# Two thirds of a conditioning projection: scaled and summed on GpSimd, with one TensorE group a part

## The chip, the cores and the metric

The kernel runs on one core of one Trainium2 chip. The metric is device time in microseconds (us) of that core, median of three runs; lower is better.

## The reference, cut to what matters

One layer of a decoder block for 256 tokens of width 1024. A conditioning vector `c` of 1024 numbers gives, through one projection with a 1024 x 6144 matrix, six vectors of 1024 (shift, scale and gate for each of two halves of the layer):

```python
c_act = jax.nn.silu(c)
mod = (c_act @ ada_w[layer] + ada_b[layer])[:, None, :]
sh1, sc1, gt1, sh2, sc2, gt2 = jnp.split(mod, 6, axis=-1)
n = rms_norm(h, norm1_g[layer]) * (1.0 + sc1) + sh1
mix = token_mixer(n, w_in[layer], ...)           # attention, mLSTM, merge
h = h + (1.0 + gt1) * mix
n = rms_norm(h, norm2_g[layer]) * (1.0 + sc2) + sh2
h = h + (1.0 + gt2) * moe_ffn(n, ...)            # 4 of 32 experts a token
out = rms_norm(h, final_g)
```

`ada_w` is 24 MB in float32. The first third of its columns (part 0: `sh1`, `sc1`) is needed before the large projection `w_in`; parts 1 (`gt1`, `sh2`) and 2 (`sc2`, `gt2`) are needed only after the token mixers.

## The kernel before

Everything is float32. All weights up to the experts stream through a ring of 12 slots in SBUF, each 128 partitions x 2048 columns (1 MB). An order written out by hand, `sched`, is walked by each engine, which does its own share of each item; `order` is the list of those items that bring weights, and SyncE (SP) walks it and issues one load an item (L529 for a chunk of `ada_w`, L539 for a block of `w_in`). A load waits until the item that had the slot 12 places earlier has freed it (`owners_before`, `freed`), and the queue is in order, so a load that waits holds all behind it.

Part 0 of the conditioning takes eight chunks (`("ada", 0, k)`, 128 rows of `ada_w` x 2048 columns each) near the start. Parts 1 and 2 are spread over the wide stage, a loop of 16 rounds (i = 0 to 15): each has one block of `w_in` (`project`, L687 or L693, 32 matmuls), pieces of the mixers, and one chunk `("ada", p, k)`. For a chunk TensorE issues four matmuls (`ada`, L743), which run in four column groups of the array: the weights are `crep[:, k, :]`, the activated `c` of the chunk's 128 rows repeated in 32 columns, the moving side is 512 columns of the chunk. All eight chunks of a part add into one PSUM bank. `("mod", p)`, after rounds 7 and 15, is DVE's alone: it adds the bank to the bias (L1551) and signals `mod_done`. Matmuls in float32 have two records each.

What surrounds the chunks in the first rounds matters here. After round 0's projection TensorE computes the gates (`gates`, L815 and L818) and DVE works on them (L1581 to L1594, small operations each waiting for the one before, with ScalarE between). In rounds 0 to 3 DVE also runs a causal convolution over the projected block (`conv`, L1607 twice and L1610 six times, then L1620). In round 1 it computes the hidden layer of the compressed keys (L1628 to L1635), for which TensorE waits before `cmp_keys` (L832), in round 2 after the projection and before chunk k = 2. DVE copies the result (L1638, L1639); after the chunk TensorE computes `cmp_scores` (L846), which waits for the copies. DVE subtracts the maximum from these scores (L1648, `cmp_sub`), and TensorE waits for that before the first head's scores (`head_scores(0)`, L863, round 3). DVE finishes the compressed part (L1650 to L1654) and then runs the last convolution and the head's softmax (L1660, ScalarE L1388, L1666, L1667, L1671 twice, `probs_done`), for which TensorE waits before `head_turn(0)` (L875, round 4). From round 4 on there is no convolution.

GpSimd (POOL) makes constants and masks at the start, starts a few small loads at 31 us, then waits for `merged_done` (L656) at the end of the mixers.

After the wide stage come the up-projections, the output product, the second norm and the router, and then the experts: 384 loads of 1 MB (L510), each consumed in turn by L1126 and L1197.

Of the kernel before, what the change touches and what calls it, by code (L numbers as in the profile page):

```python
# [5 lines left out]
ALU = mybir.AluOpType  # L6
# [7 lines left out]
P = 128  # L14


def hybrid_block(nc, x, c, ada_w, ada_b, norm1_g, w_in, pe_k, pe_v, cw1_k, cw2_k, cw1_v, cw2_v,
# [4 lines left out]
    TT, KD = T // P, D // P  # L22
# [82 lines left out]
    loads, order, at_, per_slot = {}, [], first, [0] * RING  # L105
# [16 lines left out]
    with ExitStack() as ctx:  # L122
        def sb(name, shape, dt=F32):
            return ctx.enter_context(nc.sbuf_tensor(name, shape, dt))
# [4 lines left out]
        def sem(name):  # L129
            return ctx.enter_context(nc.semaphore(name))  # L130
# [15 lines left out]
        small = sb("small", [P, 276])  # L146
        crep = sb("crep", [P, KD, 32])
        wgate = sb("wgate", [P, KD, 32])

# [2 lines left out]
        ring = stage[:, 0:(RING + EXTRA) * RW].rearrange("p (s n) -> p s n", n=RW)  # L154
# [120 lines left out]
        ccol, g1col, g2col = (cols[:, i * KD:(i + 1) * KD] for i in range(3))  # L275
# [21 lines left out]
        OB = [psum("OB0"), psum("OB1")]  # L297
# [7 lines left out]
        arrived_odd = {i: sem(f"arrived_odd{i}") for i in range(EXTRA)}  # L305
        ring_free = sem("ring_free")
        ada_chunk = sem("ada_chunk")
        mix_chunk = sem("mix_chunk")
        mix_tile0 = sem("mix_tile0")
        x_in = sem("x_in")  # L310
# [3 lines left out]
        params_done = sem("params_done")  # L314
# [20 lines left out]
        crep_done = sem("crep_done")  # L335
        mod_done = sem("mod_done")
# [99 lines left out]
        freed, n_proj, n_ada = {}, 0, 0  # L436
        for item in order:
            if item[0] == "proj":
                n_proj += 1
                freed[item] = (proj_done, n_proj)  # L440
            elif item[0] == "ada":
                n_ada += 1
                freed[item] = (ada_chunk, n_ada)
            elif item[0] == "compress":
                freed[item] = (hid_done, item[1] + 1)
            elif item[0] == "up":
                freed[item] = (up_done, 4 * (item[1] + 1))
            else:
                freed[item] = (mix_chunk, item[1] + 1)
        owner = {}  # L450
        for item in order:
            s, n, at_, _ = loads[item]
# [14 lines left out]
        def arrive(eng, item):  # L467
            s, _, _, count = loads[item]
            eng.wait_ge(arrived[s], count)
# [124 lines left out]
        def _(pool):  # L594
# [20 lines left out]
            for j in range(4):  # L615
                ins = pool.memset(sel0[32 * j:32 * j + 1, :], 1.0)
# [35 lines left out]
            with nc.allow_non_contiguous_dma(reason="gate columns"):  # L652
                pool.dma_start(wgate[:, :, 0:24], w_in[:, C_NG:C_NG + 24].rearrange("(k p) n -> p k n", p=P)).then_inc(gate_w_in, 16)
                pool.dma_start(wgate[:, :, 24:32], w_in[:, C_IF:C_IF + 8].rearrange("(k p) n -> p k n", p=P)).then_inc(gate_w_in, 16)

            pool.wait_ge(merged_done, 1)  # L656
            pool.iota(iota_f[:, 0:NBLK, :], pattern=[[SLOTS, NBLK], [1, SLOTS]], base=0, channel_multiplier=0,
                      allow_small_or_imprecise_dtypes=True).then_inc(iota_made, 1)
# [14 lines left out]
        def _(pe):  # L673
            mm, tr = pe.matmul, pe.transpose
# [54 lines left out]

            def ada(item):  # L730
                _, p, k = item
                if p == 0 and k == 0:
                    pe.wait_ge(crep_done, 1)
                if p == 1 and k == 0:

                    pe.wait_ge(params_done, 1)
                if p == 2 and k == 0:

                    pe.wait_ge(mod_done, 2)
                arrive(pe, item)  # L740
                bank = OB[min(p, 1)]
                for j in range(4):
                    last = mm(bank[32 * j:32 * j + 32, :], crep[:, k, :],  # L743
                              ring[:, loads[item][0], j * 512:(j + 1) * 512],
                              start=(k == 0), stop=(k == KD - 1), tile_position=(0, 32 * j), skip_group_check=True)
                last.then_inc(ada_chunk, 1)

            def spread(bank, p, j):
# [283 lines left out]
            for item in sched:  # L1032
                kind = item[0]
                if kind == "small":
                    small_rows()
                elif kind == "params":
                    params()
                elif kind == "ada":
                    ada(item)
                elif kind == "mod_cols":  # L1040
                    mod_cols(item[1])
                elif kind == "turn":
                    turn_n()
                elif kind == "proj":
                    project(item)
                elif kind == "gate_sums":
                    gate_sums()
                elif kind == "gates":
                    gates()
                elif kind == "compress":  # L1050
                    compress(item)
                elif kind == "cmp_fold":
                    cmp_fold()
                elif kind == "gate_cols":
                    gate_cols()
                elif kind == "cmp_keys":
                    cmp_keys()
                elif kind == "cmp_scores":
                    cmp_scores()
                elif kind == "head_scores":  # L1060
                    head_scores(item[1])
                elif kind == "head_turn":
                    head_turn(item[1])
                elif kind == "head_out":
                    head_out(item[1])
                elif kind == "ml_scores":
                    ml_scores(item[1])
                elif kind == "ml_out":
                    ml_out(item[1])
                elif kind == "ml_turn":  # L1070
                    ml_turn()
                elif kind == "up":
                    up(item)
                elif kind == "gate_rows":
                    gate_rows(item[1])
                elif kind == "mix":
                    arrive(pe, item)
                    if item[1] == 0:
                        pe.wait_ge(merged_done, 1)
                    mix(item[1], 0)  # L1080
                elif kind == "mix_tile":
                    for i in range(2 * item[2], 2 * item[2] + 2):
                        mix(i, 1)
                elif kind == "second_norm":
                    second_norm(item[1])
                elif kind == "logits":
                    logits(item[1])
                elif kind == "router":
                    router()
# [152 lines left out]
            with pe.Fori(0, NE // 2) as pair:  # L1242
                for j in range(2):
                    cnt, before = tokens_and_blocks(pe, pair * 2 + j)
# [213 lines left out]
        def _(dve):  # L1458
# [16 lines left out]
            for item in sched:  # L1475
                kind = item[0]
# [18 lines left out]
                elif kind == "norm":  # L1495
                    dve.wait_ge(ssq_done[0], 1)
                    root(var_done[0], std_done[0], 1, ssq, std, rstd, D)
                    for s in range(TT):
                        ins = ts_(ntok[:, s, :], xres[:, s, :], rstd[:, s:s + 1], None, ALU.mult)
                    ins.then_inc(ntok_done, 1)  # L1500
                elif kind == "second_norm":
# [6 lines left out]
                    for half in range(2):  # L1508
                        ins = tt_(ntok[:, s, half * HD:(half + 1) * HD], (OB, PJ)[s][half][:, :],
                                  rg1[:, half * HD:(half + 1) * HD], ALU.mult)  # L1510
# [13 lines left out]
                elif kind == "mod_cols":  # L1524
# [7 lines left out]
                    if i == 0:  # L1532
                        dve.wait_ge(cols_done, 1)
                        for q in (1, 3):
                            dve.wait_ge(nT_copied[1], q // 2 + 1)
                            for k in (2 * q, 2 * q + 1):
                                ins = ts_(nT[:, k, :], nT[:, k, :], scol[:, 0, k:k + 1], bcol[:, 0, k:k + 1], ALU.mult, ALU.add)  # L1537
# [7 lines left out]
                    dve.wait_ge(rows_used, 1)  # L1545
                elif kind == "mod":
                    p = item[1]
                    dve.wait_ge(ada_chunk, KD * (p + 1))
                    if p == 0:
                        dve.wait_ge(adab_in, 16 * 4)  # L1550
                    tt_(modrow[:, p, :], modrow[:, p, :], OB[min(p, 1)][:, :], ALU.add).then_inc(mod_done, 1)  # L1551
# [337 lines left out]
```

## Time and profile before

| | |
|---|---|
| median of 3 runs | 1346.53 us (1345.15 to 1348.01) |
| profiled execution, its own time | 1346.62 us |
| its span | 1344.6 us |
| mean granted TensorE clock | 0.925 of 2.4 GHz |
| TensorE busy | 1132.5 us, 84% of the span |
| DVE busy | 318.2 us, 24% |
| ScalarE busy | 194.0 us, 14% |
| GpSimd busy | 16.3 us, 1% |
| DMA, mean over the span | 346 GB/s |

The share of TensorE is a mean over stages with different limits: in the wide stage it is busy throughout, and in most of the expert stage it waits for weights, while DMA moves 418 GB/s. A row of a timeline has the start (us from the span's start), the length, the engine, the line of the kernel, the operation, what it writes and reads, and how many instructions are merged in the row; brackets hold the idle time before it and what ended it.

### The profile page before, as it was taken

What the parts mean: (1) busy time and instruction counts of PE and PEld (TensorE: products, weight loads), DVE (VectorE), ACT (ScalarE), POOL (GpSimd) and SP (SyncE); (2) the same over time, 40 slices, a digit from 0 to 9 for tenths busy, and PEclk for the clock granted to TensorE, in tenths of its full rate; (3) what the DMA queues carried; (4) which work ended last, traced back from release to release, by engine and by line L of the source; (5) the groups of instructions that cost most, each with busy time, mean ns of one, the idle gap of its engine ahead of it and who ended that gap; (6) DMA issues with size and microseconds to landing.
All of it is one profiled execution on the core that took longest, in us unless ns stands there. A gap on an engine that the chain in (4) does not pass through costs nothing.

```text
span 1344.6 us, 18996 instructions
## 1 busy us (share of the span) xinstructions
PE 1132.5 (84%) x6216; PEld 458.1 (34%) x6217; DVE 318.2 (24%) x726; ACT 194.0 (14%) x361; POOL 16.3 (1%) x45
## 2 busy tenths in 40 slices
PE   4999999999799999999877776767787787777895
PEld 1887676774233333333211111111221221112231
DVE  1135221242322113222112211211112212111134
ACT  1122221101111111111111111111111111111112
POOL 3000000000000000000000000000000000000000
PEclk9999999999699999999988878887988898889898
DMA  9996444536299999699999999999999999999993
GB/s 344 294 381 200 157 156 157 184 123 214 109 368 417 418 417 374 250 386 418 418 417 417 417 418 418 418 418 418 418 417 417 417 418 418 418 417 418 417 382 142
DMA packets 108208, 464.89 MB, mean 346 GB/s; under 512 B 15700, under 2 KB 35288, under 8 KB 72344
## 3 DMA queue, kind: packets, MB, share of 16 engines
q1 hardware_dynamic: 107128, 462.49, 86.9%
q0 software_dynamic: 576, 1.26, 0.4%
q10 hardware_dynamic: 480, 0.79, 0.2%
q8 instruction: 17, 0.28, 0.1%
q14 instruction: 7, 0.06, 0.0%
HBM read 463.47 MB, written 1.05 MB: 345 GB/s over the span
## 4 chain that ended last, share of the span: by engine, by line
PE 49%; DMA 26%; SPq 20%; issue 2%; DVE 2%; ACT 1%; DVEq 0%; ACTq 0%
DMA stage<-in_exp_w_dram 24%; SPq L510 19%; PE SC L1126 9%; PE PJ L687 9%; PE PJ L1197 7%; PE PJ L1098 3%; PE PJ L693 3%; PE PJ L945 2%; PE SC L1135 2%; DMA stage<-in_ada_w_dram 2%; PE PT L1143 2%; PE OB L1143 1%; PE OB L743 1%; PE SC L863 1%; PE PJ L1106 1%
## 5 line engine op out<-in xcount | busy, mean ns | idle before, releaser
L1126 PE MATMUL SC<-stage 128*32 128x512 f32 (+1 forms) x2240 | 417.9, 701 | 160.2 <-DMA stage<-in_exp_w_dram 121.1
L1126 PEld LDWEIGHTS SC<-stage 128*32 128x32 f32 (+1 forms) x2240 | 96.2, 126 | 472.8 <-DMA stage<-in_exp_w_dram 302.1
L1197 PE MATMUL PJ<-stage 128*32 128x512 f32 (+1 forms) x1120 | 169.8, 596 | 0.8 <-DMA stage<-in_exp_w_dram 0.8
L1836 DVE TENSOR_SCALAR stage<-SC 128x512 f32<-128x512 f32 x35 | 24.2, 692 | 524.1 <-PE SC L1126 524.1
L687 PE MATMUL PJ<-nT,stage 128*128 128x256 f32 x512 | 116.0, 386 | 2.2 <-DVE nT L1537 2.2
L687 PEld LDWEIGHTS PJ<-nT,stage 128*128 128x128 f32 x512 | 97.3, 192 | 24.0 <-issue 11.0
L1440 ACT ACTIVATE stage<-stage 128x512 f32<-128x512 f32 x35 | 22.0, 630 | 485.3 <-DVE stage L1836 485.3
L1197 PEld LDWEIGHTS PJ<-stage 128*32 128x32 f32 (+1 forms) x1120 | 47.6, 119 | 120.6 <-issue 113.0
L1098 PE MATMUL PJ<-ntok,stage 128*64 128x512 f32 x288 | 77.9, 664 | 4.3 <-DVE stage L1795 4.3
L1445 ACT ACTIVATE stage<-PJ 128x512 f32<-128x512 f32 x35 | 20.9, 597 | 230.1 <-PE PJ L1197 230.1
L1795 DVE TENSOR_SCALAR stage<-stage 128x64 f32 x72 | 15.0, 251 | 164.0 <-issue 164.0
L1440 ACT ACT_TABLE_LOAD x35 | 44.9, 1283 | 55.0 <-issue 55.0
L1098 PEld LDWEIGHTS PJ<-ntok,stage 128*64 128x64 f32 x288 | 21.8, 154 | 64.2 <-issue 64.2
L1843 DVE COPY stage<-PJ 128x512 f32<-128x512 f32 x35 | 24.2, 691 | 68.3 <-PE PJ L1226 68.3
L1143 PE MATMUL PT<-stage 64*128 64x512 f32 x140 | 39.5, 641 | 0.7 <-ACT stage L1445 0.7
L1135 PE MATMUL SC<-stage 32*32 32x512 f32 (+1 forms) x288 | 39.4, 617 | 0.0
L743 PE MATMUL OB<-stage,crep 128*32 128x512 f32 x192 | 28.8, 679 | 11.1 <-DMA stage<-in_ada_w_dram 9.8
L693 PE MATMUL PJ<-stage,nT 128*128 128x256 f32 (+1 forms) x192 | 36.2, 347 | 0.0
L1143 PE MATMUL OB<-stage 64*128 64x512 f32 x140 | 35.9, 589 | 0.0
L693 PEld LDWEIGHTS PJ<-stage,nT 128*128 128x128 f32 x192 | 31.5, 191 | 6.6 <-issue 3.4
L945 PE MATMUL PJ<-stage 128*128 128x256 f32 x128 | 28.4, 381 | 1.7 <-issue 1.7
L945 PEld LDWEIGHTS PJ<-stage 128*128 128x128 f32 x128 | 24.1, 190 | 6.3 <-issue 2.8
(324 smaller groups left out, 738.4 us busy)
## 6 DMA issues: line engine op xcount, KB each, us to landing
stage<-in_exp_w_dram SPq DMA_DIRECT2D x384, 1024.0 KB, 20.7
stage<-in_ada_w_dram SPq DMA_DIRECT2D x24, 1024.0 KB, 10.3
stage<-in_w_in_dram SPq DMA_DIRECT2D x19, 1024.0 KB, 9.6
stage<-in_w_out_dram SPq DMA_DIRECT2D x4, 1024.0 KB, 4.8
stage<-in_w_in_dram SPq DMA_DIRECT2D x8, 256.0 KB, 5.2
stage<-in_w_up_nsa_dram SPq DMA_DIRECT2D x1, 2048.0 KB, 7.8
stage<-in_w_up_ml_dram SPq DMA_DIRECT2D x1, 2048.0 KB, 7.7
xres<-in_x_dram SPq DMA_DIRECT2D x1, 1024.0 KB, 16.0
```

Source lines behind the costliest of these rows:

```text
L510: sp.dma_start(dst, src).then_inc(arrival(odd, ch), 16)
L687: last = mm(bank[:, col:col + T], w[:, k, n0:n0 + P], nT[:, k, :], start=(k == 0), stop=(k == KD - 1), skip_group_check=True)
L693: last = mm(bank[:, col:col + n], nT[:, k, s * P:(s + 1) * P], w[:, k, n0:n0 + n], start=(k == 0), stop=(k == KD - 1), skip_group_check=True)
L743: last = mm(bank[32 * j:32 * j + 32, :], crep[:, k, :], ring[:, loads[item][0], j * 512:(j + 1) * 512], start=(k == 0), stop=(k == KD - 1) ...
L945: last = mm(PJ[q % 2][:, i * T:(i + 1) * T], w[:, k, (2 * q + i) * P:(2 * q + i + 1) * P], src[:, k, :], start=(k == 0), stop=(k == 3), sk ...
L1098: last = mm(XB[64 * half:64 * half + 64, :], onehot[:, s, :], ntok[:, s, half * HD:(half + 1) * HD], start=(s == 0), stop=(s == TT - 1), t ...
L1126: last = mm(out_, lhs[:, 0:n], quarter(rows, q), tile_position=(0, col), skip_group_check=True, **flags)
L1135: last = mm(out_, sel_e[group, 0:n], b1all[group, :].rearrange("p (g n) -> p g n", g=2), start=True, stop=False, tile_position=(32 * q, co ...
L1143: last = mm(ACC[s][half][:, :], GT[64 * half:64 * half + 64, s * P:(s + 1) * P], ysb[64 * half:64 * half + 64, :], start=False, stop=False ...
L1197: last = mm(XB[r0:r0 + n, :], lhs, weights(ch, (k % 2) * D + half * HD, (k % 2) * D + (half + 1) * HD), start=first, stop=final, tile_posi ...
L1440: A(sgm, glu, ACT.Sigmoid, scale=ALPHA).then_inc(sig_glu, 1)
L1836: ts_(two(glu), HH[:, :, 0:HD // 2], LIMIT, None, ALU.min).then_inc(glu_min, 1)
```

## The change

Parts 1 and 2 of the conditioning leave TensorE but for their last step. For every chunk, GpSimd multiplies the slot in place by the activated `c`, one scalar a partition (four instructions of 512 columns), and then adds the previous chunk's slot, which holds the sum so far (four more, except for k = 0). After k = 7 the slot holds 128 x 2048 partial sums, and TensorE adds them over the partitions with one group of four matmuls whose weights are ones (`ada_over_partitions`), at the place of `("mod", p)`. A slot of chunk k is freed when the sum of chunk k + 1 is made (`ada_summed`), that of k = 7 by the TensorE group. `before` in the added code is the previous chunk's slot.

```diff
+        ones32 = sb("ones32", [P, 32])
...
             elif item[0] == "ada":
-                n_ada += 1
-                freed[item] = (ada_chunk, n_ada)
+                _, p, k = item
+                n_ada += p == 0
+                if p == 0:
+                    freed[item] = (ada_chunk, n_ada)
+                elif k < KD - 1:
+                    freed[item] = (ada_summed, KD * (p - 1) + k + 2)
+                else:
+                    freed[item] = (ada_chunk, KD + p)
...
+            pool.memset(ones32[:], 1.0).then_inc(ones32_made, 1)
+            pool.wait_ge(crep_done, 1)
+            for p in (1, 2):
+                for k in range(KD):
+                    arrive(pool, ("ada", p, k))
+                    parts = [slice(512 * q, 512 * q + 512) for q in range(4)]
+                    chunk, before = ring[:, loads[("ada", p, k)][0], :], ring[:, loads[("ada", p, max(k - 1, 0))][0], :]
+                    for part in parts:
+                        ins = pool.tensor_scalar(chunk[:, part], chunk[:, part], ccol[:, k:k + 1], None, ALU.mult)
+                    ins.then_inc(ada_scaled if k else ada_summed, 1)
+                    if k:
+                        pool.wait_ge(ada_scaled, (KD - 1) * (p - 1) + k)
+                        pool.wait_ge(ada_summed, KD * (p - 1) + k)
+                        for part in parts:
+                            ins = pool.tensor_tensor(chunk[:, part], chunk[:, part], before[:, part], ALU.add)
+                        ins.then_inc(ada_summed, 1)
             pool.wait_ge(merged_done, 1)
...
             def ada(item):
                 _, p, k = item
-                if p == 0 and k == 0:
+                if p:
+                    return
+                if k == 0:
                     pe.wait_ge(crep_done, 1)
-                if p == 1 and k == 0:
-                    pe.wait_ge(params_done, 1)
-                if p == 2 and k == 0:
-                    pe.wait_ge(mod_done, 2)
                 arrive(pe, item)
-                bank = OB[min(p, 1)]
                 for j in range(4):
-                    last = mm(bank[32 * j:32 * j + 32, :], crep[:, k, :],
+                    last = mm(OB[0][32 * j:32 * j + 32, :], crep[:, k, :],
                               ring[:, loads[item][0], j * 512:(j + 1) * 512],
                               start=(k == 0), stop=(k == KD - 1), tile_position=(0, 32 * j), skip_group_check=True)
+                last.then_inc(ada_chunk, 1)
+
+            def ada_over_partitions(p):
+                if p == 1:
+                    pe.wait_ge(params_done, 1)
+                    pe.wait_ge(ones32_made, 1)
+                else:
+                    pe.wait_ge(mod_done, 2)
+                pe.wait_ge(ada_summed, KD * p)
+                for j in range(4):
+                    last = mm(OB[1][32 * j:32 * j + 32, :], ones32[:, :],
+                              ring[:, loads[("ada", p, KD - 1)][0], j * 512:(j + 1) * 512],
+                              start=True, stop=True, tile_position=(0, 32 * j), skip_group_check=True)
                 last.then_inc(ada_chunk, 1)
...
+                elif kind == "mod" and item[1]:
+                    ada_over_partitions(item[1])
...
                 elif kind == "mod":
                     p = item[1]
-                    dve.wait_ge(ada_chunk, KD * (p + 1))
+                    dve.wait_ge(ada_chunk, KD + p)
```

## Rows read from the trace of the kernel before

**Rows 1.** The page's first part: busy time of each engine.
```profile
PE 1132.5 (84%) x6216; PEld 458.1 (34%) x6217; DVE 318.2 (24%) x726; ACT 194.0 (14%) x361; POOL 16.3 (1%) x45
```

**Rows 2.** Windows: stretch, length, engines' busy time, clock, DMA share, GB/s.
```profile
83.00:180.00 97.00, 97.00 (x556) 71.16 (x547) 41.29 (x111) 24.86 (x77) 0.00 (x0) 1.00 0.65 215
180.00:266.00 86.00, 86.00 (x442) 61.94 (x444) 15.69 (x51) 15.05 (x48) 0.00 (x0) 1.00 0.47 160
...
630.00:1270.00 640.00, 491.83 (x2760) 122.46 (x2762) 124.37 (x257) 74.70 (x107) 0.00 (x0) 0.87 1.02 418
```

**Rows 3.** Windows of L743 alone, wide stage: PE and PEld busy time.
```profile
83.00:180.00 97.00, 8.73 (x64) 1.49 (x64) 1.00 0.65 215
180.00:268.00 88.00, 8.53 (x64) 1.26 (x64) 1.00 0.48 162
```

**Rows 4.** Timeline of all engines, rounds 6 and 7.
```profile
153.43 1.06 PE L743 MATMUL OB<-stage,crep 128*32 128x512 f32 x8
...
154.43 7.17 PE L693 MATMUL PJ<-stage,nT 128*128 128x256 f32 x32
...
156.96 1.03 DVE L1671 TENSOR_TENSOR stage<-stage,small 128x256 f32<-128x256 f32 x2
...
163.55 0.55 PE L875 MATMUL PT<-ident,stage 128*128 128x128 f32 x3
```

**Rows 5.** Timeline of DVE, rounds 0 to 4.
```profile
82.54 0.47 DVE L1581 TENSOR_SCALAR stage<-SC,stage 4x256 f32<-4x256 f32 x1 [33.39 <-PE SC L818]
...
94.16 2.71 DVE L1610 SCALAR_TENSOR_TENSOR stage<-stage 128x256 f32<-128x256 f32 x6
...
98.49 0.22 DVE L1635 TENSOR_TENSOR stage<-stage 128x60 f32<-128x60 f32 x1
...
101.62 0.27 DVE L1639 COPY stage<-PT 15x128 f32<-15x128 f32 x1
...
107.53 0.41 DVE L1648 TENSOR_TENSOR stage<-stage,small 128x240 f32<-128x240 f32 x1
...
109.78 0.41 DVE L1654 TENSOR_TENSOR stage<-stage,small 128x240 f32<-128x240 f32 x1
112.00 0.73 DVE L1607 TENSOR_SCALAR stage<-stage 128x256 f32<-128x256 f32 x2 [1.81 <-ACT stage L1337]
...
120.21 1.03 DVE L1671 TENSOR_TENSOR stage<-stage,small 128x256 f32<-128x256 f32 x2
```

**Rows 6.** Timeline of PE, rounds 2 to 4.
```profile
100.85 0.30 PE L832 MATMUL PT<-stage 128*128 128x30 f32 x2
...
102.27 0.28 PE L846 MATMUL OB<-stage 64*128 64x15 f32 x1
...
104.16 7.17 PE L687 MATMUL PJ<-nT,stage 128*128 128x256 f32 x32
111.26 0.49 PE L863 MATMUL SC<-stage 64*128 64x128 f32 x2
...
113.99 1.07 PE L743 MATMUL OB<-stage,crep 128*32 128x512 f32 x8
...
122.00 0.49 PE L875 MATMUL PT<-ident,stage 128*128 128x128 f32 x3
```

**Rows 7.** Groups of instructions of POOL by line: count, busy us, mean ns.
```profile
L635 POOL TENSOR_SCALAR_AFFINE_SELECT sel<-sel 4x512 f32<-4x512 f32 x1 | 0.6, 628 | 0.1
...
L628 POOL TENSOR_SCALAR_AFFINE_SELECT tmaskb<-tmaskb 128x128 bf16<-128x128 bf16 x1 | 0.3, 319 | 0.1
...
L625 POOL TENSOR_SCALAR_AFFINE_SELECT cmaskb<-cmaskb 128x128 bf16<-128x128 bf16 x1 | 0.3, 287 | 0.1
```

**Rows 8.** Line L529 between 50 and 100 us: the loads of chunks 1,0 to 1,7.
```profile
L529 SPq DMA_DIRECT2D stage<-in_ada_w_dram x8: 340/3523/4867, 55.0 to 94.0; - x8
...
DMA to landing us min/median/max: 10.0/12.7/14.7
```

**Rows 9.** Timeline of PE, the first projection of all, after a pause.
```profile
36.39 8.83 PE L687 MATMUL PJ<-nT,stage 128*128 128x256 f32 x32 [2.19 <-DVE nT L1537]
```

More of the change, by code:

```diff
@@ L307, in hybrid_block @@
         ada_chunk = sem("ada_chunk")
+        ada_summed = sem("ada_summed")
+        ada_scaled = sem("ada_scaled")
+        ones32_made = sem("ones32_made")
         mix_chunk = sem("mix_chunk")
```

## The prediction

> **What bounds the kernel now.** I read the page first: TensorE is busy 84% of the span, GpSimd 1% [rows 1]. That mean hides two stages, so next the windows. From 83 to 266 us, the wide stage, TensorE is busy 97.00 of 97 and 86.00 of 86 us at full clock, while DMA moves 215 and 160 GB/s: TensorE sets the pace. From 630 to 1270 us DMA moves 418 GB/s and TensorE is busy 492 of 640 us: DMA sets the pace [rows 2]. The expert stage starts when the router's table is made, its loads before that wait for slots freed by TensorE, and those between run with room to spare. So a microsecond taken from the wide stage moves all behind it and comes off the end whole, and one added there is paid whole.
>
> Third, the timelines of TensorE and DVE between 82 and 122 us, for which TensorE work depends on DVE, and with what room. The reader is to see there that DVE works almost without pause: conv, gates, compressed keys, scores, softmax [rows 5].
>
> **The change part by part.**
>
> *Removed from TensorE.* Sixteen groups of L743 in the wide stage, 128 records in two windows [rows 3]. One holds its queue for 1.00 us: it starts at 153.43 and the next projection at 154.43 [rows 4]. Two groups come back, the sums over partitions at rounds 7 and 15, of the same four matmuls of 512 columns. Net 14 x 1.00 = 14.0 us.
>
> *What of it can't be had.* In round 2 the chunk stood between L832 and L846, and L846 needs DVE's copies, which end at 101.62 + 0.27 = 101.89; L846 began at 102.27 [rows 5, 6]. So without the chunk it can start 0.35 us earlier, not 1.00: 0.65 lost. Gain so far 13.35 us.
>
> *GpSimd's work.* 16 x 4 scalings and 14 x 4 additions of 512 columns. The trace has neither operation. The nearest row is a select with one read and one write of 512 columns, 628 ns, though on 4 partitions [rows 7]. I take 0.63 us for a scaling. An addition reads two tensors: at least the same 0.63, and if its two reads follow one another twice that, 1.26. Between them I take 0.95. A chunk is then 4 x (0.63 + 0.95) = 6.3 us; the bounds are 5.0 and 7.6.
>
> In a sentence apart: the Trainium skill (GPSIMD Engine Reference, section Elementwise — side-by-side cycle accounting) gives 4497 ns for an addition of 2048 columns, from which I estimate 1.12 us for 512; no row here shows it, and a chunk would be 7.0 us by it.
>
> *Is GpSimd in time?* The loads of part 1 are issued from 55 to 94 us and land 10 to 15 us later [rows 8], the first therefore near 70 us and then one about every 5 us. At 6.3 us a chunk GpSimd has a backlog from 70 us on and is busy without a break; it ends part 1 near 70 + 50 = 120. TensorE wants it at the end of round 7, whose projection alone ended at 154.43 + 7.17 = 161.6 us [rows 4]. It is late only above (160 - 70) / 8 = 11 us a chunk. Slots: chunk 1,0 must be free for the load of 1,6, issued at about 85 us before, and it is free near 80. The queue is otherwise held by projections as before. Part 2 arrives one chunk a round, and a round (a projection of 7.1 us, head scores of 2.7 and more) is longer than a chunk, so GpSimd keeps up. What GpSimd has to do later (the iotas and small loads behind `merged_done`) waits until about 300 us anyway. The cost of its work on the path is nothing, as long as it disturbs nobody.
>
> *Does it disturb DVE?* GpSimd has never worked beside a long DVE operation in this trace: between the start's constants (to 11.4 us) and the iotas at 300 us it is idle. This is the unknown of the change. Call w the mean time that a DVE operation with two SBUF inputs waits because a GpSimd instruction is reading SBUF. From below w is 0: one such DVE operation and a GpSimd select overlapped at 6.0 us, and the select took 319 ns against 287 for its like [rows 7], next to nothing. A gain is excluded, since nothing of DVE's moves away. From above w is one whole GpSimd instruction: after each DVE operation a waiting GpSimd instruction goes first. Its mean is (0.63 + 0.95) / 2 = 0.79 us, at most 0.95.
>
> Now the count of such operations on the three stretches where TensorE has hardly any room:
>
> A. From the gates to the hidden layer of the keys (L1581 at 82.54 to L1635, ended at 98.71 [rows 5]). With two chunks gone TensorE comes to L832 at 100.85 - 2.00 = 98.85 [rows 6]: room 0.14 us. With two SBUF inputs there are 5 in the gates' chain, 12 of L1610 (six at 94.16, six before), one L1620, three of the hidden layer: 21. TensorE waits 21w.
>
> B and C together. From the copies' end (101.89, about when L846 can start) to `probs_done` (120.21 + 1.03 = 121.24). DVE's own time: to the end of L1648 (107.94) 6.05 us with 8 such operations (conv 6, L1620, L1648); from there to the end of L1654 (110.19) 2.25 us with 3; then conv, L1620 and softmax, from 112.00 to 121.24, 9.24 us with 10. Sum 17.54 + 21w. TensorE needs from L846 to L875 122.00 - 102.27 = 19.73, less one chunk, 18.73 [rows 5, 6]. It waits 21w - 1.19 in all, partly before L863, mostly before L875. With w = 0 a different path holds: the convolution starts 0.74 us after the projection's end (111.26) and ends the softmax 9.98 us after it, against 9.74 for TensorE: 0.24 us lost.
>
> Later rounds have room: probabilities ended at 157.99, L875 needed them at 163.55 [rows 4], 5.6 less 1.0 us, against three such operations. No cost.
>
> So the waits are 42w - 1.19 us. I take w = 0.65: about 13 of 21 follow directly on another and meet a whole instruction (0.79), the others, behind a pause or an operation that is not affected, half of one (0.40). That is 27.3 - 1.2 = 26.1 us. Long waits also cost clock: the projection after a pause took 8.83 us against 7.17 [rows 4, 9], 1.66 more, and I count that for two of the waits, 3.3 us.
>
> Whether w is near its upper or its lower end I choose by mechanism, as no row decides. In a sentence apart: the Trainium skill (SBUF — State Buffer, section Who interferes with whom) says that a DVE instruction with two SBUF inputs contends with a GpSimd one that reads SBUF, and that the loser waits for the whole instruction; no row here shows it, it speaks against the change, and by it the sum is the one with w at the upper end, with w = 0 the other.
>
> *Sum.* -13.35 + 26.1 + 3.3 = +16.1 us. The profiled execution took 1346.62, the median is 1346.53, so the same; 1346.5 + 16.1 = 1362.6 us.
>
> **The rivals.**
>
> *GpSimd disturbs nobody* (w near 0). TensorE loses 14.0 us of work, 0.65 and 0.24 stay: -13.1, 1333.4 us. For it: the short overlap above, and GpSimd idle at 1%. It decides below w = 0.35 (42w - 1.19 = 13.35), with the clock's price included below 0.27. This is the case on the other side.
>
> *The disturbance is partial* (w 0.22 to 0.41, a slower rather than a blocked DVE): 42 x 0.3 - 1.2 = 11.4 us of waits, against 13.35: -2, with the clock 0 to +1; about 1346 us.
>
> *GpSimd is the bound itself.* If a chunk takes over 11 us, part 1 is late at round 7 and TensorE waits there 8 us for each us above. At twice my price, 12.6, that would be (12.6 - 11) x 8 = 13 us, near 1347 or, with the waits on DVE, far above. Against it: nothing in the rows is beyond 0.63 us for 512 columns. It is small, and is in the range's upper end.
>
> *The gain is hidden anyway.* Would hold if DMA set the pace of the wide stage; 160 to 215 GB/s against 418 speaks against it [rows 2].
>
> **How the numbers follow.** DVE held up, w above 0.41: 0.50, 1350 to 1370, likeliest 1362.6. Partial, about even: 0.10. Little or no disturbance: 0.38 (most of it at 1333 to 1336, some up to 1343). GpSimd late: 0.02, with the first. A measurement of this kernel can tell about 0.2%, 2.7 us, from no change. That gives slower 0.50, same 0.10, faster 0.40. The cases lie on both sides, so the range must take in both: from 1332 (all of the gain and a little more) to 1370 (w = 0.79 gives 42 x 0.79 - 1.19 = 32.0, + 3.3 - 13.35 = +22; with the additions at 1.26, w = 0.95, +28.7, which I leave out). The likeliest case's own range is 1352 to 1370.
>
> **What the profile after would show.** Right if: the matmuls with chunks have 64 records instead of 192, and the sums 16; GpSimd is busy from about 70 us on; L1610 takes or is spaced over 1 us instead of 0.45 in the first rounds; TensorE waits for DVE before L832, L863 and L875, some 26 us, and the granted clock dips behind these waits; the later rounds are 1.00 us shorter each. Wrong if L1610 still takes 0.48 us with its neighbours close by: then the three waits are absent, and the span is 13 us shorter. Also wrong if TensorE waits at the sums over partitions (GpSimd late), or if SP's loads of L539 are issued later than before by more than their lead.

## The result and the profile after

The changed kernel takes 1353.08 us (median of 4 runs, 1351.91 to 1354.08) against 1345.92 us (4 runs, 1345.15 to 1348.01): ratio 1.0051, 95% interval 1.0036 to 1.0066. It is 7.2 us slower. The forecast was 1362.6 us, 16.1 slower: the sign is right, the size is more than twice too large.

The page's first part, and the same windows as in [rows 2]:

```profile
PE 1128.0 (84%) x6104; PEld 461.3 (34%) x6105; DVE 343.8 (25%) x726; ACT 193.8 (14%) x361; POOL 191.3 (14%) x166
```

```profile
83.00:180.00 97.00, 85.06 (x437) 65.49 (x426) 58.62 (x102) 21.12 (x64) 96.33 (x66) 0.89 0.57 196
180.00:266.00 86.00, 86.00 (x423) 65.95 (x420) 23.64 (x59) 17.67 (x58) 61.95 (x44) 1.00 0.51 184
```

TensorE does less in all (1128.0 against 1132.5 us), yet between 83 and 180 us it is idle for 12 us and its granted clock is 0.89, where it was busy throughout at 1.00. DVE is busy for 58.62 us there against 41.29 with the same number of operations or fewer: its operations have become longer. From 180 us on TensorE is full again.

The waits of TensorE from 60 to 300 us (line, releaser, us in total, times, longest):

```profile
PE PT L870 <- DVE stage L1675: 7.9, 1, 7.9
PE PT L913 <- DVE stage L1711: 3.2, 1, 3.2
...
PE OB L884 <- DVE stage L1679: 0.8, 1, 0.8
```

These are L832, L875 and L846 of the kernel before. The prediction had named L832, L863 and L875; before L863 TensorE does not wait, and there is a short wait before L846 in its place. DVE's timeline shows how they come about; it answers to [rows 5]:

```profile
82.36 0.47 DVE L1621 TENSOR_SCALAR stage<-SC,stage 4x256 f32<-4x256 f32 x1 [33.39 <-PE SC L856]
...
90.02 6.51 DVE L1650 SCALAR_TENSOR_TENSOR stage<-stage 128x256 f32<-128x256 f32 x6
...
98.91 3.45 DVE L1650 SCALAR_TENSOR_TENSOR stage<-stage 128x256 f32<-128x256 f32 x6
...
105.62 1.21 DVE L1675 TENSOR_TENSOR stage<-stage 128x60 f32<-128x60 f32 x1
...
108.54 0.27 DVE L1679 COPY stage<-PT 15x128 f32<-15x128 f32 x1
...
132.64 1.49 DVE L1711 TENSOR_TENSOR stage<-stage,small 128x256 f32<-128x256 f32 x2
```

and GpSimd's beside it (L676 scales, L682 adds):

```profile
66.28 12.35 POOL L676 TENSOR_SCALAR stage<-stage,small 128x512 f32<-128x512 f32 x8 [32.79 <-DMA stage<-in_ada_w_dram]
...
90.53 5.72 POOL L682 TENSOR_TENSOR stage<-stage 128x512 f32<-128x512 f32 x4
96.23 6.73 POOL L676 TENSOR_SCALAR stage<-stage,small 128x512 f32<-128x512 f32 x4
103.05 4.92 POOL L682 TENSOR_TENSOR stage<-stage 128x512 f32<-128x512 f32 x4
```

The reader is to lay the two on each other. Six operations of the convolution take 2.71 us in [rows 5]. Under additions (90.53 to 96.25) they take 6.51, under scalings (98.91 to 102.36) 3.45. The addition of 60 columns at 105.62 takes 1.21 us instead of 0.22, 0.99 more, most of a GpSimd addition.

GpSimd is also slower than assumed: a scaling of 512 columns takes 1.56 us (median), an addition 1.27, and a chunk of part 1 takes 11.2 to 12.6 us from k = 1 on. The two lines, with least, median and greatest ns of one:

```profile
L676 POOL TENSOR_SCALAR stage<-stage,small x64: 1552/1562/2255, 66.3 to 235.8; 128x512 f32<-128x512 f32 x64
L682 POOL TENSOR_TENSOR stage<-stage x56: 1252/1265/1713, 78.7 to 241.1; 128x512 f32<-128x512 f32 x56
```

The clock falls too, once during the first wait and once behind the second. Windows, last three numbers granted clock, DMA share, GB/s:

```profile
100.00:107.00 7.00, 0.12 (x1) 0.12 (x1) 6.51 (x14) 1.26 (x3) 6.92 (x6) 0.66 0.81 292
107.00:113.00 6.00, 5.19 (x40) 4.73 (x41) 5.85 (x11) 0.01 (x1) 6.00 (x4) 0.50 0.52 176
113.00:117.00 4.00, 4.00 (x13) 3.30 (x12) 2.99 (x5) 0.88 (x2) 3.92 (x4) 0.64 0.00 0
...
134.00:138.00 4.00, 3.82 (x18) 2.46 (x19) 0.87 (x3) 0.64 (x2) 4.00 (x4) 0.80 1.07 389
138.00:144.00 6.00, 6.00 (x17) 4.44 (x18) 2.92 (x6) 1.72 (x8) 5.92 (x6) 0.57 0.04 16
```

When TensorE goes on after the 7.9 us wait, the granted clock is 0.50 (1.2 GHz), and TensorE works at it for about 9 us; behind the second wait it does so again, for about 7. It costs what TensorE's timeline shows, next to [rows 6]:

```profile
106.89 0.63 PE L870 MATMUL PT<-stage 128*128 128x30 f32 x2 [7.92 <-DVE stage L1675]
107.45 0.61 PE L872 MATMUL PT<-stage 128*15 128x64 f32 x4
...
112.40 8.88 PE L716 MATMUL PJ<-nT,stage 128*128 128x256 f32 x32
121.21 0.49 PE L901 MATMUL SC<-stage 64*128 64x128 f32 x2
...
134.18 0.55 PE L913 MATMUL PT<-ident,stage 128*128 128x128 f32 x3 [3.21 <-DVE stage L1711]
...
138.95 9.22 PE L722 MATMUL PJ<-stage,nT 128*128 128x256 f32 x32
```

Two projections of 8.88 and 9.22 us instead of 7.17 (1.7 and 2.1 more), the compressed scores from L884 to the projection 3.53 instead of 1.89 us (1.6), the head scores from 135.20 to 138.95 3.75 instead of the 2.63 of those before them (121.21 to 123.84; 1.1), and the key products from 106.89 to 108.06 1.17 instead of 0.63 (0.5): 7.0 us.

**A measure for the wide stage.** The profiles differ by up to 3.4 us before anything of this change acts (the gate sums start between 71.0 and 74.5 us), in part as the clock is granted sooner or later: from 34 to 45 us it is 0.69 to 1.00. So the kernels are compared from the start of the gate sums (L807 before, 73.02 us) to the start of the up-projection (L945, 266.82): 193.80 us before, 197.86 after, 4.1 more. Before, then after:

```profile
73.02 1.07 PE L807 MATMUL OB<-nT,wgate 128*32 128x256 f32 x16
...
266.82 14.34 PE L945 MATMUL PJ<-stage 128*128 128x256 f32 x64
```

```profile
72.83 1.07 PE L845 MATMUL OB<-nT,wgate 128*32 128x256 f32 x16
...
270.69 14.34 PE L983 MATMUL PJ<-stage 128*128 128x256 f32 x64
```

### The profile page after: what moved, and what is told of

The parts are those of the page before. It is cut to its first block, busy times and chain, and to the rows that moved or that the text cites. A ratio compares the mean times of both kernels' runs of the same rounds, so it can differ in the third digit from the quotient of the medians.

```text
span 1350.1 us, 18908 instructions
## 1 busy us (share of the span) xinstructions
PE 1128.0 (84%) x6104; PEld 461.3 (34%) x6105; DVE 343.8 (25%) x726; ACT 193.8 (14%) x361; POOL 191.3 (14%) x166
## 4 chain that ended last, share of the span: by engine, by line
PE 46%; DMA 26%; SPq 21%; DVE 4%; issue 3%; ACT 1%; DVEq 0%; ACTq 0%
DMA stage<-in_exp_w_dram 24%; SPq L522 19%; PE SC L1166 8%; PE PJ L716 7%; PE PJ L1237 7%; PE PJ L1138 3%; PE PJ L722 2%; PE PJ L983 2%; PE SC L1175 2%; PE PT L1183 2%; DMA stage<-in_ada_w_dram 2%; PE OB L1183 1%; PE SC L901 1%; PE PJ L1146 1%; PE OB L1006 1%
## 5 line engine op out<-in xcount | busy, mean ns | idle before, releaser
L676 POOL TENSOR_SCALAR stage<-stage,small 128x512 f32<-128x512 f32 x64 | 104.6, 1649 | 32.8 <-DMA stage<-in_ada_w_dram 32.8
L682 POOL TENSOR_TENSOR stage<-stage 128x512 f32<-128x512 f32 x56 | 70.6, 1293 | 1.2
```

The costliest lines, as they stand in the source:

```text
L676: ins = pool.tensor_scalar(chunk[:, part], chunk[:, part], ccol[:, k:k + 1], None, ALU.mult)
L682: ins = pool.tensor_tensor(chunk[:, part], chunk[:, part], before[:, part], ALU.add)
```

## The experiments

The theory: the additions of GpSimd hold up DVE operations with SBUF inputs, each for about the rest of one whole addition; TensorE, which has no room in rounds 0 to 4, waits for DVE, and then works at half clock for some microseconds. Against it stood the order of slots and loads, GpSimd's scalings, its busy time as such, and something in the expert stage.

**One column.** Both kinds of GpSimd instruction on one column instead of 512:

```diff
-ins = pool.tensor_scalar(chunk[:, part], chunk[:, part], ccol[:, k:k + 1], None, ALU.mult)
+ins = pool.tensor_scalar(chunk[:, part.start:part.start + 1], chunk[:, part.start:part.start + 1], ccol[:, k:k + 1], None, ALU.mult)
...
-ins = pool.tensor_tensor(chunk[:, part], chunk[:, part], before[:, part], ALU.add)
+ins = pool.tensor_tensor(chunk[:, part.start:part.start + 1], chunk[:, part.start:part.start + 1], before[:, part.start:part.start + 1], ALU.add)
```

> The changed kernel, but each of GpSimd's 64 scalings and 56 additions works on one column instead of 512 (parts 1 and 2 of the conditioning are then wrong; the order and every wait stay). Theory A (the additions hold up DVE's operations with two SBUF inputs, and TensorE waits for DVE): the three waits of TensorE before the key products, the scores and the first head's transposes fall from 11.9 us to about 0.2, the clock stays at 1.00 from 83 to 180 us, and only TensorE's saving is left, 13.1 us: 1333 us. Rival B (slots freed late, or loads, or the sums over partitions, cost the time): waits remain on TensorE, over 1340 us. Rival C (the expert stage is slower by itself, as the profile's 1.6 us more between 270 us and the end suggests): about 1335, with that 1.6 us kept.

Measured 1313.39 us, 20 less than the 1333 expected, but this total says little: the kernel leaves most of the sums out, so its conditioning is another, and behind the wide stage it takes 1058.8 us where the changed kernel takes 1079.4. The likely reason, not tested, is that the router then sends other numbers of tokens to the experts. I had overlooked it; of this kernel and the next two only the wide stage is read. It takes 181.09 us, 12.7 less than before (expected 13.1). TensorE's waits are 0.5 and 0.3 us. Slots, loads, semaphores and sums are all as in the changed kernel, so its loss of 11.1 us of waits is not in them.

The clock was expected to stay at 1.00 from 83 to 180 us, and it did not: it is 0.98, and from 103 to 106 us 0.50, behind the 0.5 us wait and the small matmuls of the compressed scores. The projection there takes 1.7 us more than 7.17:

```profile
102.11 8.86 PE L716 MATMUL PJ<-nT,stage 128*128 128x256 f32 x32
```

So the first 1.7 us of clock come with GpSimd all but idle. In the kernel before, and in the kernels below that keep the chunk of round 2 on TensorE with nothing of GpSimd's beside it, the clock is 1.00 there. That it is the missing chunk which makes the difference is likely, but no run changes that alone.

**Scalings alone, additions alone.** The edit above for one of the two lines.

> The changed kernel with the 56 additions cut to one column, the 64 scalings whole (part 1 and 2 wrong). Theory A in the form that the trace suggests, only additions block: in the changed kernel six convolution operations took 3.4 us under scalings against 2.7 before, so 0.12 us each, 42 x 0.12 = 5 us of DVE delay at most, 2 to 4 us of waits on TensorE: 1335 to 1338 us. Rival D (every GpSimd instruction that reads SBUF blocks whole, the scaling 1.6 us long): 42 waits of up to 1.6 us, slower than the changed kernel, over 1360 us.

> The changed kernel with the 64 scalings cut to one column, the 56 additions whole (part 1 and 2 wrong). Theory A: a chunk takes 5.1 us, about as long as one takes to arrive, so GpSimd adds nearly without a break from 70 to 105 us and is then done with part 1. The 21 operations up to the key products wait about 0.7 us each: 15 us in that one place instead of 7.9, little after it; with 3 to 5 us of lower clock 1348 to 1354 us, no faster than the changed kernel although GpSimd does less than half of the work. Rival D (waits go with GpSimd's busy time): 70.6 of 175 us of work left, so about 5 us of waits: 1340 us.

| | GpSimd busy, 83 to 180 us | waits of TensorE | wide stage |
|---|---|---|---|
| one column | 23.5 | 0.8 | 181.1 |
| scalings whole | 79.8 | 3.7 | 185.9 |
| additions whole | 62.9 | 15.5 | 199.0 |
| both (the change) | 96.3 | 11.9 | 197.9 |

The waits do not go with GpSimd's busy time: the kernel with additions alone has less of it than the one with scalings alone and four times its waits. 13.3 of its 15.5 us are before the key products, where 15 were expected. It is no faster than the changed kernel, though GpSimd does less. The scalings cost TensorE 3.7 us, within the 2 to 4 expected; 0.8 of it the kernel with one column has too. DVE's timeline with additions alone:

```profile
88.56 1.64 DVE L1628 TENSOR_TENSOR_SCAN stage<-stage 4x256 f32<-4x256 f32 x1
...
91.81 1.24 DVE L1634 TENSOR_SCALAR stage<-stage 128x48 f32<-128x48 f32 x1
93.09 2.58 DVE L1647 TENSOR_SCALAR stage<-stage 128x256 f32<-128x256 f32 x2
...
109.12 1.28 DVE L1663 COPY stage<-stage 128x128 f32<-128x128 f32 x1
```

The scan took 0.68 us before, the scaling of 48 columns 0.17, the two of 256 columns 0.74 together, the copy 0.22: operations with one SBUF tensor, with scalars from SBUF or none, wait as well, which the prediction had not counted.

**The disturbance alone.** The kernel before, and beside its TensorE chunks the same GpSimd work on the idle `ntok`:

```diff
+for k in range(KD):
+    arrive(pool, ("ada", 1, k))
+    for part in halves:                     # four of 512 columns of ntok
+        ins = pool.tensor_scalar(part, part, ccol[:, k:k + 1], None, ALU.mult)
...
+    if k:
+        for q, part in enumerate(halves):
+            ins = pool.tensor_tensor(part, part, xres[:, 0, 0:HD], ALU.add)
```

> The kernel before, with all 24 chunks on TensorE, and beside them GpSimd doing the scalings and additions of part 1 (32 and 28 instructions of 512 columns, at the same arrivals) on a scratch area that nobody else reads in that time. The result is the reference's. It measures the disturbance alone. In the changed kernel DVE's stretch to the key products grew by 8.1 us and the one from the copies to the first probabilities by 6.0. TensorE has here two chunks more of room (2.1 us) before the key products and one more later, so Theory A: 6.0 + 5.6 = 11.6 us of waits on TensorE and 4 to 6 us of lower clock behind them, 16 to 18 us slower than before: 1362 to 1365 us. Rival B (the loss lies in the new order of slots and loads, which is absent here): no change, 1346 us.

Measured 1360.85 us, ratio 1.0124 (1.0101 to 1.0147), 14.4 us slower, where 16 to 18 were expected; wide stage 205.9, 12.1 more. TensorE waits 6.1 us for the key products (expected 6.0) and 1.2 us for the first probabilities (5.6 expected, since TensorE itself comes late to them at the lower clock). Rounds, slots and loads are those of the kernel before, so GpSimd's mere work beside DVE costs 12 us of the wide stage. Behind it another 1.7 us are lost (1079.5 us to the end instead of 1077.8), for which no run shows a cause. Six operations of the convolution take 6.52 and 3.46 us:

```profile
90.08 6.52 DVE L1627 SCALAR_TENSOR_TENSOR stage<-stage 128x256 f32<-128x256 f32 x6
...
98.98 3.46 DVE L1627 SCALAR_TENSOR_TENSOR stage<-stage 128x256 f32<-128x256 f32 x6
```

**The length of an addition.** Each in four of 128 columns, or the four of a chunk in one of 2048:

```diff
-for part in parts:
+for part in [slice(128 * q, 128 * q + 128) for q in range(16)]:     # or one slice(0, 2048)
     ins = pool.tensor_tensor(chunk[:, part], chunk[:, part], before[:, part], ALU.add)
```

> The changed kernel with each addition of 512 columns cut in four of 128 (16 a chunk). Same arithmetic. A DVE operation that waits for the rest of one whole GpSimd instruction (Theory A) can now wait 0.42 us at most instead of 1.2 (from the spacings 0.15 us for one column and 1.23 for 512), while GpSimd's additions take in all longer, 6.7 us a chunk instead of 5. Waits on TensorE fall from 11.9 to about 7 us and the clock's part with them: 1346 to 1349 us. If the two share the port by bandwidth, or what counts is GpSimd's busy time: 1353 us or more.

> The changed kernel with the four additions of a chunk made one of 2048 columns. Theory A: single DVE operations that wait up to 4.4 us appear, but there is only one such block a chunk, and in the 5 us DVE gets through no operation instead of four. Waits in all about the same or a little less: 1349 to 1355 us, with the largest duration of the convolution's operation over 2.5 us instead of 1.5. If the wait is not for a whole instruction, that largest duration stays at 1.5 us.

With 128 columns: 1350.35 us, ratio 1.0034 (1.0021 to 1.0047), above the 1346 to 1349 expected. The waits for DVE fall from 11.9 to 5.5 us (7 expected), but a new one appears that was not expected, 8.4 us for GpSimd at the sums over partitions, as its chunk now takes 13 to 15 us; this is the rival in which GpSimd is late, made real. With 2048 columns: 1364.3 us, ratio 1.0127 (1.0113 to 1.0142), slower than the 1349 to 1355 expected, with 20.7 us of waits in all, 3.3 of them for ScalarE. The signature is there:

```profile
89.08 4.93 DVE L1632 TENSOR_TENSOR_SCAN stage<-stage 4x256 f32<-4x256 f32 x1
...
100.41 5.05 DVE L1660 SCALAR_TENSOR_TENSOR stage<-stage 128x512 f32<-128x512 f32 x1 [0.70 <-ACT stage L1406]
...
112.34 4.90 DVE L1660 SCALAR_TENSOR_TENSOR stage<-stage 128x512 f32<-128x512 f32 x1
```

and GpSimd's additions at those times:

```profile
88.96 4.51 POOL L682 TENSOR_TENSOR stage<-stage 128x2048 f32<-128x2048 f32 x1
...
100.39 4.51 POOL L682 TENSOR_TENSOR stage<-stage 128x2048 f32<-128x2048 f32 x1
...
112.12 4.57 POOL L682 TENSOR_TENSOR stage<-stage 128x2048 f32<-128x2048 f32 x1
```

An operation of 0.68 us takes 4.93: it begins with the addition and ends 0.5 us behind it, as do the two below. So the wait is for the whole instruction. I had argued that one long block costs no more than four short ones. It costs more; what fits this is that DVE gets nothing done during it, where beside short additions about one operation each gets through (six in 6.51 us beside additions of 1.27).

**Behind the dense stretch.** Part 2 alone on GpSimd, started when the first head's probabilities are made; then chunks 5 to 7 of part 1 too:

```diff
+pool.wait_ge(probs_done, 1)
-for p in (1, 2):
+for p in (2,):                              # second kernel: both, part 1 from k = K1 = 5
...
-    if p:
+    if p == 2:                              # second: if p == 2 or (p == 1 and k >= K1)
         return
```

> Part 1 on TensorE as before; part 2 alone on GpSimd, started when the first head's probabilities are made (behind DVE's dense stretch, about 121 us); one group of ones for part 2. The result is the reference's. Theory A: 7 groups of 1.00 us less on TensorE, the dense stretch undisturbed, and in later rounds the softmax has some 4.6 us of room against 3 operations that wait under 1.3 us each: 7 us faster, 1339 us. If the softmax is held up beyond its room or GpSimd (11.3 us a chunk) ends part 2 late, TensorE waits in rounds 4 to 15 and it is 1343 us or above.

> As the kernel with part 2 alone on GpSimd, and chunks 5 to 7 of part 1 too: chunks 0 to 4 on TensorE in DVE's dense stretch, then GpSimd (from the first head's probabilities on, about 121 us) sums 5 to 7, and one group of ones adds them to the same PSUM bank. The result is the reference's. Two groups more are saved, 2.0 to 2.2 us: 1337.3 us. GpSimd ends part 1 near 122 + 28.6 = 151 us, in time for about 163, and part 2 near 240, in time for about 256; if not, TensorE waits there and it is no faster than the kernel with part 2 alone.

The first takes 1339.54 us, ratio 0.9943 (0.9929 to 0.9956), 7.1 us faster than before, as expected; the second 1336.04 (expected 1337.3), ratio 0.9929 (0.9916 to 0.9942). Neither has a wait of TensorE for DVE or GpSimd between 60 and 262 us. The wide stages are 185.6 and 183.4 us: 8.2 us for 7 groups and 10.4 for 9, so a group is worth 1.16 us, not 1.00. The granted clock is 1.00 from 83 to 180 us in both.

**The expert stage.** In the changed kernel 1.6 us more were lost between the up-projection and the end. The chain of work shows in the expert stage a DMA piece for every pair of experts, here before and after:

```profile
1012.60 24.66 DMA stage<-in_exp_w_dram
1072.82 24.69 DMA stage<-in_exp_w_dram
```

```profile
1017.16 24.72 DMA stage<-in_exp_w_dram
1077.53 24.72 DMA stage<-in_exp_w_dram
```

A pair takes 60.2 us before and 60.4 after. From the piece at 651.10 to that at 1253.53 there are ten pairs, 60.24 us each; after, from 654.97 to 1258.62, 60.37. Of the first eight experiments those with the new tile `ones32` had 60.36 or 60.37, and the one without it (the disturbance alone) 60.24.

> The kernel with part 2 and chunks 5 to 7 of part 1 on GpSimd behind the dense stretch, without the new tile of 32 columns of ones: TensorE takes 32 columns of the 128x128 tile of ones that exists. Theory E (the new tile, allocated ahead of the ring, moves the ring by 128 bytes a partition, and the expert loads are slower for it: a pair of experts takes 60.36 us in every kernel with the tile, 60.25 without): a pair takes 60.25 us again and 1.6 us come back, 1334.5 us. Rival F (the pair's time goes with something else that GpSimd's work leaves, or is chance of the chip): 60.36 stays, 1336 us.

> The changed kernel with the existing tile of ones instead of the new one. Theory E: 60.25 us a pair, 1.6 us less than the changed kernel, 1351.3 us, with the wide stage as in it (up-projection at 270.7). Rival F: 1353 us.

> The kernel before with an unused tile of 32 float32 columns allocated ahead of the ring, nothing else. Theory E: a pair of experts takes 60.36 instead of 60.25 us, 1.6 us slower, 1348.0 us. Rival F: nothing changes, 1346.4 us.

```diff
 wgate = sb("wgate", [P, KD, 32])
+pad32 = sb("pad32", [P, 32])                # the last of the three; the others delete ones32
```

| | per pair | median, us | ratio to before |
|---|---|---|---|
| late, no tile | 60.25 | 1335.36 | 0.9912 (0.9899 to 0.9925) |
| after, no tile | 60.24 | 1352.52 | 1.0045 (1.0029 to 1.0062) |
| before, with an unused tile | 60.37 | 1348.02 | 1.0010 (1.0001 to 1.0019) |

The unused tile alone does it: 0.13 us a pair, 1.8 us in all. The pair's time shows it in each of the kernels; of the totals only that of the unused tile is clear of zero, and in the other two the 0.6 and 0.7 us that come back are less than the runs' spread, and less than the 1.6 expected. From the up-projection to the end the profiles of kernels with the tile and complete sums take 1079.2 to 1081.5 us, those without it 1076.3 to 1077.8, but for the disturbance alone with its 1079.5. The changed kernel without the tile waited 14.5 us for DVE in its profile instead of 11.9 (8.9 and 5.1 at the two large places), though only the tile differs: the waits of one profile are good to some microseconds.

**The best version.** The late kernel with chunk 4 of part 1 too (`K1 = 4`):

> As the first kernel of this call, with chunk 4 of part 1 on GpSimd too. One group more is saved, 1.0 to 1.1 us: 1333.4 us. GpSimd starts near 119.4, ends part 1 near 160.1 (before it was 148.6 and a chunk is 11.5) against about 161.9 when TensorE wants it, and part 2 near 246 against 252. If a chunk takes only 0.5 us more than that in part 1, TensorE waits and there is no gain.

1334.72 us, ratio 0.9911 (0.9898 to 0.9923), with no wait of TensorE for DVE or GpSimd between 60 and 262 us and a wide stage of 182.2 us, 1.1 less; 1333.4 was expected. It is the fastest of all, 11.5 us ahead of the kernel before and 18 ahead of the changed one. Its advantage of 0.6 us over the version with `K1 = 5` is within the spread.

## Why the prediction was wrong

*Where the pace is set, and that a microsecond of the wide stage comes off whole.* Right: in the two late kernels without the new tile 10.4 and 11.6 us of the stage became 10.9 and 11.5 us of the total.

*14.0 us taken from TensorE.* 15.2 us, 1.2 more. In rounds 8 to 15, where TensorE waits for nobody, the stretch from the projection to the up-projection took 98.53 us before (from 168.29) and 90.36 after (from 180.33), 8.2 for 7 groups, 1.17 each; the row used gave the spacing within the queue in one round. In rounds 0 to 7 the kernel with one column is 4.5 us shorter than the one before, and holds 0.8 us of waits and the 1.7 of clock: 7.0 for 7 groups. The 0.65 us that could not be had are among the waits (0.5 us before the compressed scores). The two projections of round 8, before and after:

```profile
168.29 7.17 PE L687 MATMUL PJ<-nT,stage 128*128 128x256 f32 x32
```

```profile
180.33 7.17 PE L716 MATMUL PJ<-nT,stage 128*128 128x256 f32 x32
```

*DVE is held up, and TensorE waits for it at three places, in rounds 0 to 4, and not later.* Right for the additions and for two of the three places; before L863 there was no wait. The Trainium skill (SBUF — State Buffer, section Who interferes with whom) says that the second to start waits for the whole instruction; by that rule the additions' 4.5 us should be seen in single DVE operations, and the trace agrees (4.93 us for one of 0.68). For GpSimd's scalings, which read SBUF too, the measurement differs from that rule: they take 1.56 us, and a DVE operation with two SBUF inputs takes 0.12 us more beside them.

*The step that failed: w = 0.65 us.* The stretch to the key products grew from 16.17 to 24.47 us, 8.3 us for 21 operations, 0.40 each. The one from the copies to the probabilities took 25.32 us against the 17.54 counted, 7.8 for 21, 0.37 each. So w was 0.38, and 42w - 1.19 gives 14.9 us instead of 26.1; with it the prediction's own sum is +4.9, 1351.4 us. Such a w lies among those of the rival that it had priced near 1346 us and given 0.10, the partial disturbance (0.22 to 0.41), though not for that rival's reason, a DVE that is slowed rather than blocked. Two assumptions made it. First, that a scaling blocks like an addition: it costs a DVE operation 0.12 us ((3.45 - 2.71) / 6), an addition 0.63 ((6.51 - 2.71) / 6). Second, that scalings are short: at 1.56 us, not 0.63, they fill more than half of GpSimd's time. The additions, the part that blocks, are thereby spread out: about 5 of each 11 to 12 us. The row used for the price was a select on 4 partitions, and it was off by 2.5 for the scaling and 1.3 for the addition.

*TensorE's waits, given w.* 11.9 us and not 14.9, as TensorE came to the first head's transposes 3.3 us late for its own reason, the clock.

*The clock, 3.3 us.* It cost 7.0: not the next projection alone was slowed, but also small matmuls before it. 1.7 of it came with one column too, behind a wait of 0.5 us.

*No cost in memory.* Missed: 1.6 us in the expert stage by the tile of 128 bytes a partition. No step of the sum had asked what a new tile moves.

Together: -15.2 + 11.9 + 7.0 + 1.6 = +5.3 us, against +5.5 in the spans of the two profiles. The medians are 7.2 us apart; the profiled run was the fastest of its four. That the measured 1353.08 us lies inside the likeliest case's own 1352 to 1370 is luck: the right w alone would have put it below, and the misses that followed cancel in part (-1.9 and -3.0 for the groups and the waits, +3.7 and +1.6 for the clock and the tile); the rest is that the medians lie further apart than the two profiles.

*GpSimd in time.* Right, but by less room than stated. Part 1 took it from 66.3 to 154.9 us, 11.1 a chunk on the mean instead of 6.3 and about the bound of 11. TensorE, held up, came for it at 179.3 us; in the kernel with one column, where nothing holds it up, it came at 162.9, still 8 us later than the sums were ready here. With 16 additions a chunk it did wait.

## What to carry to other kernels

Before work goes to GpSimd, look at what DVE does at that time and how much room TensorE has for it: idle time of GpSimd is free only where DVE is idle or early. If it must run beside DVE, short additions hold up less than long ones; better is to start it behind the dense stretch, which turned 7 us lost into 11 gained with most of the same instructions. And a new tile ahead of a large streamed buffer can cost time by itself; here an existing tile did the same work. Whether it is free behind the buffer was not tried.

## What was not expected of the hardware

- A GpSimd `tensor_scalar` of 512 float32 columns in place, with a scalar a partition, takes 1.56 us; a `tensor_tensor` of the same size, which reads twice as much, 1.27, and of 2048 columns 4.5 us.
- That `tensor_scalar` leaves a DVE operation with two SBUF inputs nearly alone (0.12 us each); the `tensor_tensor` holds it up for a whole instruction, and DVE's `tensor_scalar` with scalars from SBUF (1.24 us for one of 0.17) and its copy within SBUF (1.28 for 0.22) too. Why the two differ stays open.
- 128 bytes a partition ahead of the ring in SBUF make 24 MB of expert loads 0.13 us slower (60.24 to 60.37 us). Shown by an unused tile alone. The ring and the mixers' working memory are one tile and both moved; what in the address does it was not tried.
